# Ending the projection 24 score groups ahead of the attention, with block 0 mixed among them

## The edit

Six things: `RATE` goes from 1.34 to 1.26, so that fewer groups are done per product and 24 of them are left when the projection ends; the halo tiles (1, 10) and (1, 11) are projected ahead of the last own tile (1, 9), which then releases the last four units; the ones in the V staging tiles, multiplied by `vld` for the halo tiles, are set back to 1.0 for tile (1, 9); all four token tiles of block 0 are mixed, normalized, cast and transposed from `lead`, one half mix each `PER` = 3 steps, all in PSUM pair 3; VectorE's part of a mix becomes a token of its own, `mxe`, one step behind TensorE's `mix` there; and block 0's sums before LN1 are made in the x1 tiles themselves instead of in `zb1` and `zb2`.

```diff
-RATE, HOLD = 1.34, 30
-LEAD, PER, NSPLIT = 3, 3, 4
+RATE, HOLD = 1.26, 30
+LEAD, PER, NSPLIT = 2, 3, 4
...
-XSEQ = [(0, n) for n in range(2, 10)] + [(1, n) for n in range(2, 12)] + [(0, n) for n in range(4, 10)]
+XSEQ = [(0, n) for n in range(2, 10)] + [(1, n) for n in (2, 3, 4, 5, 6, 7, 8, 10, 11, 9)] + [(0, n) for n in range(4, 10)]
...
-                if i < NKV and (c, n) in ((0, 7), (1, 3), (1, 7), (1, 11)) and k == (11 if n <= 9 else 7):
+                if i < NKV and (c, n) in ((0, 7), (1, 3), (1, 7), (1, 9)) and k == 11:
                     self.defer(4, "more")
...
-        self.lead += [(LEAD, ("done1",)), (LEAD, ("ssq", 0))]
-        for half in range(2):
-            self.take("mix", 0, 0, half, pair=3)
-            self.lead.append((LEAD + 1 + 2 * half, ("mix", 0, 0, half)))
-        self.lead += [(LEAD + 4, ("ap1", 0, 0)), (LEAD + 4, ("xl2", 0, 3)), (LEAD + 4, ("wr5",))]
-        for half in range(2):
-            self.take("mix", 0, 1, half)
-            self.lead.append((LEAD + 5 + half, ("mix", 0, 1, half)))
-        self.lead += [(LEAD + 6, ("ap1", 0, 1))]
+        self.lead += [(LEAD, ("ssq", 0)), (LEAD + 1, ("done1", "D"))]
+        for tt in range(4):
+            for half in range(2):
+                self.take("mix", 0, tt, half, pair=3)
+                at = LEAD + 1 + PER * (2 * tt + half)
+                self.lead += [(at, ("mix", 0, tt, half)), (at + 1, ("mxe", 0, tt, half))]
+            self.lead.append((at + 3, ("ap1", 0, tt)))
+            self.lead += [(at + 7 if tt < 3 else at + 4, (op, 0, tt)) for op in ("cast", "tr")]
+            if tt == 0:
+                self.lead += [(at + 2, ("xl2", 0, 3)), (at + 6, ("done1", "A"))]
+        self.lead.append((at + 4, ("wr5",)))
         self.lead.sort(key=lambda it: it[0])
-        for tt in range(4):
-            if tt > 1:
-                self.mix(0, tt)
-                tl.append(("ap1", 0, tt))
-            tl.append(("cast", 0, tt))
-            tl.append(("tr", 0, tt))
...
+def z_of(tb, tt, x1, zb1):
+    return x1[tt] if tb == 0 else zb1
...
-                    if k > (1 if tb else 2):
-                        w.wait_ge(s_a1n, k - (1 if tb else 2))
-                    if k == 2:
-                        w.wait_ge(s_pv, NG)
+                    zb = z_of(tb, tt, x1, zb1)
+                    if tb:
+                        w.wait_ge(s_a1n, k - 1)
+                    elif tt == 2:
+                        w.wait_ge(s_ym, n_ym)
...
+                        if n == 10:
+                            e.tensor_scalar(out=v_ones(j), in0=v_ones(j), scalar1=vld[:, 0:1], scalar2=None, op0=ALU.mult).then_inc(s_ved, 1)
+                        else:
+                            e.memset(v_ones(j), 1.0).then_inc(s_ved, 1)
```

More of the change, by code:

```diff
@@ L137, in tile_steps @@
                     yield
-        if 8 <= i < 16 or i >= NKV:
+        if c == 1 and n < 10 or i >= NKV:
             yield from self.conv_steps(i)
@@ L199, in proj_steps @@
                     self.tl.append(("p2", ("sq", 0)))
-                if k in (5, 16) and 8 <= i < 16 or k in (3, 6) and NKV <= i <= NKV + 2:
+                if k in (5, 16) and c == 1 and n < 10 or k in (3, 6) and NKV <= i <= NKV + 2:
                     self.tl.append(("wguc", self.nwgu))
                     self.nwgu += 1
-                if i < NKV and (c, n) in ((0, 7), (1, 3), (1, 7), (1, 11)) and k == (11 if n <= 9 else 7):
+                if i < NKV and (c, n) in ((0, 7), (1, 3), (1, 7), (1, 9)) and k == 11:
                     self.defer(4, "more")
@@ L354, in count @@
         self.gb_use = {p: k for k, p in enumerate(p for p in evacs if prods[p][0] == "gb")}
-        self.v_edit = tally(prods[p][1:4] for p in evacs if prods[p][0] == "v" and prods[p][1:3] == (1, 10))
+        self.v_edit = tally(prods[p][1:4] for p in evacs if prods[p][0] == "v" and prods[p][1:3] in ((1, 10), (1, 9)))
         self.vm, self.vm_use, nuse = {}, {}, [0] * 4
@@ L429, in mix @@
             self.tl.append(("mix", tb, tt, half))
+            self.tl.append(("mxe", tb, tt, half))
     def mix_late(self, tb, tt):
@@ L695, in build_nc @@
     x2 = [t[:] for t in (x2a, x2b, x2c)]
-    zbs = [zb1, zb2]
     x1 = [t[:] for t in (x1a, x1c, x1d, x1e, x1f, x1g, x1h)]
@@ L998, in tokens @@
             def tokens(t):
-                if t[0] == "done1":
+                if t == ("done1", "A"):
                     w.wait_ge(s_evD, len(P1.evD))
@@ L1153, in tokens @@
             def tokens(t):
-                if t[0] == "done1":
+                if t == ("done1", "D"):
                     w.wait_ge(s_prod, len(prods))
                     w.wait_ge(s_evA, len(P1.evA))
-                    w.wait_ge(s_ym, n_ym)
                 elif t[0] == "sq" and t[1] == 0:
@@ L1169, in tokens @@
                     e.tensor_scalar(out=rs[tb % 2][:], in0=pp[u][:, 0, 0:8], scalar1=ALPHA * ALPHA / 512.0, scalar2=LN_EPS * ALPHA * ALPHA, op0=ALU.mult, op1=ALU.add).then_inc(s_rsv, 1)
-                elif t[0] == "mix":
+                elif t[0] == "mxe":
                     tb, tt, half = t[1:]
@@ L1179, in tokens @@
                     si = mix_slot(tb, tt)
-                    zb = zbs[si]
-                    if k > (1 if tb else 2):
-                        w.wait_ge(s_a1n, k - (1 if tb else 2))
-                    if k == 2:
-                        w.wait_ge(s_pv, NG)
+                    zb = z_of(tb, tt, x1, zb1)
[3 more added lines that the diff above has]
+                        w.wait_ge(s_ym, n_ym)
                     w.wait_ge(s_mmx, 2 * kk - 1)
@@ L1294, in _ @@
                         w.wait_ge(s_init, 2 + j)
-                        e.tensor_scalar(out=v_ones(j), in0=v_ones(j), scalar1=vld[:, 0:1], scalar2=None, op0=ALU.mult).then_inc(s_ved, 1)
+                        if n == 10:
+                            e.tensor_scalar(out=v_ones(j), in0=v_ones(j), scalar1=vld[:, 0:1], scalar2=None, op0=ALU.mult).then_inc(s_ved, 1)
+                        else:
+                            e.memset(v_ones(j), 1.0).then_inc(s_ved, 1)
                     if P1.ev_eng[p] != "D":
@@ L1423, in tokens @@
                     e.tensor_tensor(out=rs[tb % 2][:], in0=rs[tb % 2][:], in1=mhalf[:], op=ALU.pow).then_inc(s_rs, 1)
-                elif t[0] == "st2" or t[0] == "mix" and t[3] == 1:
-                    si = mix_slot(*t[1:3]) if t[0] == "mix" else 1
-                    w.wait_ge(s_sc0, st_no[("mix" if t[0] == "mix" else "dn",) + t[1:3]])
+                elif t[0] == "st2" or t[0] == "mxe" and t[3] == 1:
+                    si = mix_slot(*t[1:3]) if t[0] == "mxe" else 1
+                    w.wait_ge(s_sc0, st_no[("mix" if t[0] == "mxe" else "dn",) + t[1:3]])
                     e.tensor_tensor(out=sc[si][:, 1:2], in0=sc[si][:, 0:1], in1=mhalf[:, 0:1], op=ALU.pow).then_inc(s_sc1, 1)
```

## What the kernel has to compute

```python
p = x @ w_in                                   # q | k | v | u | gate_b | gate_c, 512 columns each
attn = mixed_dilated_attention(q, k, v)        # (window, dilation) = (128,1), (512,4), (2048,16), ALiBi,
                                               # the three combined by softmax(lse)
conv = gate_b * conv3_centred(gate_c * u)      # depthwise, width 3
mix  = concat(rms(attn) * g_attn, rms(conv) * g_conv) @ w_o
x = LN1(alpha * x + mix)
x = LN2(alpha * x + (silu(x @ w_gate) * (x @ w_up)) @ w_down)
```

## Where the time went without the edit

| | before |
|---|---|
| median of 3 runs | 3201.75 us (3194.91 to 3273.34) |
| profiled execution, its own time | 3197.16 us |
| its span, slowest core (all cores) | 3195.6 us (3174.8 to 3195.6) |
| TensorE busy | 3086.9 us, 97% |
| VectorE busy | 1541.7 us, 48% |
| ScalarE busy | 966.1 us, 30% |
| GpSimd busy | 1150.7 us, 36% |
| granted TensorE clock, mean of the slowest core | 0.990 |

### One profiled run, no edit

One profiled execution on the slowest core, in us unless ns is written; L12 is line 12 of the kernel. 1 busy time (PEld: TensorE's weight loads), 2 busy tenths in 40 slices (PEclk: granted clock), 3 DMA queues, 4 the chain that ended last, 5 costly groups with the idle time before them and its releaser, 6 DMA issues.

```text
span 3195.6 us, 53682 instructions; the slowest of 8 cores (3174.8 to 3195.6 us)
## 1 busy us (share of the span) xinstructions
PE 3086.9 (97%) x18688; PEld 1504.9 (47%) x18688; DVE 1541.7 (48%) x2301; ACT 966.1 (30%) x1277; POOL 1150.7 (36%) x791
## 2 busy tenths in 40 slices
PE   7999999999898879999999999999999999999998
PEld 3445555555455534444444444444444444444443
DVE  2236667676677844344444443343434443434333
ACT  1126677777676611111111111111111111111110
POOL 1302232233255634343442443434424334244230
PEclk9999999999999989999999999999999999999999
DMA  9798787777787763543544435435344354343531
GB/s 191 132 217 193 168 188 175 193 198 191 175 209 186 187 180 99 182 140 109 173 124 145 146 96 182 144 113 165 116 161 138 104 173 145 114 164 108 175 110 68
DMA packets 364181, 493.28 MB, mean 154 GB/s; under 512 B 174224, under 2 KB 288912, under 8 KB 361488
## 3 DMA queue, kind: packets, MB, share of 16 engines
q1 hardware_dynamic: 228224, 355.81, 35.8%
q0 software_dynamic: 53088, 81.33, 13.6%
q10 hardware_dynamic: 82608, 52.71, 6.8%
HBM read 433.19 MB, written 99.61 MB: 167 GB/s over the span
## 4 chain that ended last, share of the span: by engine, by line
PE 89%; DMA 4%; ACT 2%; DVE 2%; issue 2%; SPq 1%; POOL 0%; ACTq 0%; DVEq 0%; POOLq 0%; another core or an unknown queue 0%
PE ps L887 38%; PE ps L899 19%; PE ps L931 13%; PE ps L860 7%; PE ps L989 5%; PE ps L927 3%; PE ps L959 3%; DMA a_Vt<-vs 2%; DMA a_win<-w_in 1%; ACT a_PT L1100 1%; ACT a_acc L1108 1%; DVE a_acc L1353 0%; SPq L1577 0%; PE ps L847 0%; DMA a_st<-w_o 0%
## 5 line engine op out<-in xcount | busy, mean ns | idle before, releaser
L931 PE MATMUL ps<-a_xT,a_win 128*128 128x512 bf16 x2624 | 609.0, 382 | 29.0 <-ACT a_xT L1037 15.5
L887 PE MATMUL ps<-c_x1T,a_win 128*128 128x512 bf16 (+1 forms) x2816 | 620.4, 377 | 0.0
L887 PE MATMUL ps<-c_x1T,c_wr 128*128 128x512 bf16 (+1 forms) x2784 | 613.8, 377 | 0.0
L1031 ACT ACTIVATE c_sg<-ps 128x512 f32<-128x512 f32 x352 | 210.0, 597 | 1251.8 <-PE ps L887 1251.4
L1225 DVE TENSOR_TENSOR c_hTlo<-ps,c_sg 128x512 bf16<-128x512 f32 x320 | 221.1, 691 | 738.1 <-PE ps L887 726.1
L1100 ACT ACTIVATE a_PT<-ps 128x1024 bf16<-128x1024 f32 x384 | 387.3, 1023 | 134.2 <-PE ps L959 118.9
L887 PEld LDWEIGHTS ps<-c_x1T,a_win 128*128 128x128 bf16 x2816 | 273.6, 98 | 326.8
L887 PEld LDWEIGHTS ps<-c_x1T,c_wr 128*128 128x128 bf16 x2784 | 270.6, 98 | 323.0
L931 PEld LDWEIGHTS ps<-a_xT,a_win 128*128 128x128 bf16 x2624 | 251.8, 98 | 314.0 <-issue 45.8
L1343 DVE TENSOR_TENSOR a_PT<-a_PT,a_et 128x1024 bf16<-128x1024 bf16 x384 | 315.4, 835 | 163.8 <-ACT a_PT L1100 160.9
L1427 POOL TENSOR_TENSOR c_sc<-c_sc,mhalf 128x1 f32<-128x1 f32 x128 | 78.9, 616 | 831.5 <-DVE c_sc L1142 830.9
(11 more groups left out here) (123 smaller groups left out, 2870.4 us busy)
## 6 DMA issues: line engine op xcount, KB each, us to landing
a_win<-wgu SPq DMA_DIRECT2D x176, 512.0 KB, 3.6
c_wr<-wgu SPq DMA_DIRECT2D x174, 512.0 KB, 3.7
a_Vt<-vs SPq DMA_DIRECT2D x256, 192.0 KB, 4.1
yo<-c_ob POOLq DMA_DIRECT2D x63, 512.0 KB, 3.8
a_xT<-xt POOLq DMA_DIRECT2D x23, 1026.0 KB, 14.7
a_Kp<-ks ACTq DMA_DIRECT2D x16, 1024.0 KB, 10.1
a_Vt<-vs SPq DMA_DIRECT2D x64, 240.0 KB, 7.1
vs<-a_vst SPq DMA_DIRECT2D x72, 192.0 KB, 8.9
```

Source lines behind the costliest of these rows:

```text
L887: mm = e.matmul(pp[u][:, g, cols], lhsT=wr[wr_slot(gi)][:, g, k, :], rhs=x1T[:, k, cols], start=k == 0, stop=k == 7, skip_group_check=True)
L931: mm = e.matmul(bank(b)[:, 0:4 if i < 0 else 512], lhsT=win[:, cb, k, j * 128:(j + 1) * 128], rhs=rhs, start=k == 0, stop=k == 7, skip_gro ...
L1031: e.activation(out=sg[f % 2][:], in_=pp[u][:, 0, :], func=AF.Silu).then_inc(s_sg, 1)
```

## On the chip

About level: a run takes 0.36% more time than it did.

| | before | changed |
|---|---|---|
| median of 20 runs each | 3200.02 us | 3208.89 us |
| ratio to before, with its 95% interval | | 1.0036 [1.0020, 1.0051] |
| profiled execution, its own time | 3197.16 us | 3207.10 us |
| its span, slowest core (all cores) | 3195.6 us (3174.8 to 3195.6) | 3205.4 us (3178.1 to 3205.4) |
| TensorE, VectorE, ScalarE, GpSimd busy | 3086.9, 1541.7, 966.1, 1150.7 us | 3094.2, 1562.7, 965.1, 1154.9 us |

What follows compares the result with a forecast made beforehand. Up to 1090 us TensorE was taken to bound the kernel, then VectorE to pace the tail. Gains of 42 us less 20 us given back net 22 us: 3176 us against 3197.16, 8 times in 10 between 3158 and 3194 us.

Steps and rivals of the forecast that it cites:

- The wait of 9.9 us for the last units' K tile: At about 870 us TensorE waits 9.9 us for the last four units' K tile; moving the halo tiles should remove it.
- The bubble of 42 us: TensorE's 9.9 us K wait, plus 25.65 us idle and 6.8 us of low clock from 1090 to 1141 us, all regained.
- 24 groups with the mixing among them take 53 us: After the last product, about 24 groups remain with 64 mixing matmuls as filler; VectorE sets the pace, 53 us in all.
- VectorE's sum: VectorE's work per tail group: multiplication 0.89, a third of a half mix, normalization 0.4, accumulation 0.2; about 2.2 us.
- TensorE idles 17 us in the tail, and 3 us more go to the clock: In the 53 us tail TensorE's own work is 36 us, so 17 us idle, perhaps 3 us to a lower clock.
- the prediction's own formula: Low clock's cost as busy time times one minus granted clock: 25.35 * (1 - 0.73) = 6.8 us, 1090 to 1141 us.
- Phase 2 goes on behind the tail as before: Unstated assumption about the work after the attention tail: the prediction gives it no term and no size.
- The named way to the other side: GpSimd's normalization slows VectorE, in-order queues make exponentials wait for casts; tail 95 us, about 3215 us; over 2% slower: 0.02.

## Review

### Why the prediction was wrong

The prediction was 3176 us, 21 us faster than before, between 3158 and 3194; the measured ratio is 1.0036 [1.0020, 1.0051] and the median 3208.89 us. The main cause: 22 additional score groups now run behind the projection's last product. While products filled TensorE they cost 0.9 us each (an estimate); with the groups held back alone and nothing put among them, they cost 2.1 us each, 46.7 us longer from the last product to the first gate/up matmul. That is 26 us lost, and the mixing that the change puts among them hides only 21 us of its own. On top of that the first loads for block 1, which need the last attention output, now come 14.6 us after the first gate/up matmul instead of 15.7 us ahead of it, and cost 9 us there. That eats the one part that pays, 8.5 us of a wait for keys: 26.1 - 21.1 + 8.9 - 8.5 is 5.4 us, of 5.8 us measured in the mean of the cores (9.8 us on the slowest one).

- **The wait of 9.9 us for the last units' K tile goes.** Right: it is gone on every core, and with the halo tiles moved alone the kernel took 0.9968 [0.9948, 0.9988] of the time before. But the halo tiles are not what removes it here. With fewer groups per product and the halo tiles in their old order it was gone on every core as well, and the last product came at 1052.8 us against the changed kernel's 1053.2 us: the two measures pay once, not twice.
- **The bubble of 42 us, with that wait, is taken away.** Half right. TensorE's 16.2 us for the transposed x1 of block 0 are 0.3 us. But the idle time and the low clock were counted as gained in full, and put against a tail whose length was mis-sized.
- **24 groups with the mixing among them take 53 us, at VectorE's pace of 2.2 us a group.** This is the step that failed, by size: from the last product to the first gate/up matmul it took 74.6 us in the mean of the cores, 21.6 us more. VectorE's sum itself was short: on the slowest core it was busy 60.63 of 75 us, with twelve At products, 13.6 us, where eight with 9.8 us were counted, 6.1 us of accumulations where 0.2 us a group, 4.8 us, was put, and the normalizing of block 0's rows (0.81 us for each of three token tiles) not counted at all. Other parts were measured by leaving something out. With GpSimd's LN1 weights left out it took 7.1 us less: GpSimd's two passes of 2.65 us per token tile hold up VectorE's At products and multiplications (3.43 us for a pair, 2.72 us for one that takes 0.69 us alone), and the accumulation behind them, for which TensorE once waited 9.4 us (5.2 us with those passes left out). With the end of the projection's convolution spread over the groups it took 4.6 us less: ScalarE's queue had held exponentials behind a store that waited for GpSimd's convolution, 6.6 us at once. The times were then 0.9995 [0.9977, 1.0013] and 0.9997 [0.9972, 1.0022] of the kernel before, more won than the tails show, by amounts that the intervals leave open. The two were not tried together, and the other 10 us of the tail are not split by a run. The pace was taken as VectorE's alone, but without any mixing the bare groups already took 46.7 us for 22 (40 us without that one wait, which stands there too), with ScalarE busy 28.4 of 37 us, VectorE 20.4 and TensorE's scores waiting 22 us in all for exponentials, at a granted clock of 0.78.
- **TensorE idles 17 us in the tail, and 3 us more go to the clock.** Too little by the same step. In 75 us of the changed kernel TensorE worked 47.71 us at a granted clock of 0.80, so 27 us were idle, and by the prediction's own formula 47.71 * (1 - 0.80) = 9.5 us of the busy time went to the clock.
- **Phase 2 goes on behind the tail as before.** This was not said but assumed, and it is the step that was left out. The load of block 1's attention needs the store of the last unit's output. Before, it was done under the slow mixing. Now the gate and up products of block 0 begin right with the attention's end, that store is issued 11.2 us and the loads 14.6 us behind the first of them, and the stretch to block 1's first mix takes 43.3 instead of 34.4 us. ScalarE's square of block 1, ahead of the first SiLU in its queue, is where it is seen (TensorE waits 9.5 us), but moving it did not help: with the squares behind four products the wait stood at the sums of squares (9.3 us), with both behind more products at a weight tile (11.3 us), and the stretch stayed at 42.6 and 43.0 us. In the changed kernel the two loads take 4.5 and 6.0 us, near the 4.0 and 4.9 us of the kernel before, so there it is their lateness and not crowding; with the squares moved they took 9.9 and 11.5 us, and with the weights issued ahead of them too 16.3 and 17.4 us, at a stretch of 39.5 us. So what is won by order is in good part lost again to crowded loads; whether an earlier store, say one split in parts, would give the 9 us back was not tried.
- **The named way to the other side.** The price was GpSimd slowing VectorE and ScalarE's queue holding up exponentials, for a tail of 95 us and 3215 us. Both mechanisms are there, worth 7.1 and 4.6 us and not 40; the loss came from them, the bare groups' pace and the loads together. The range left no room for a small loss.

The Trainium skill, in "SBUF — State Buffer", section "SBUF: two separate sides", calls the port pair that VectorE and GpSimd share "an exclusive lock, not a bandwidth split", and says that of a VectorE operation with two SBUF inputs and a GpSimd operation that reads SBUF the one that starts first has it for its whole length. The trace agrees: a multiplication of two SBUF tiles took 2.72 us beside GpSimd's pass and 0.69 us alone, and the passes with one input in PSUM took 0.75 us either way.

### What to carry to other kernels

Work that is held back from a busy stage is not free filler for the next gap: price it by what it costs on its own (here 2.1 us a group and not 0.9), from a stretch where it runs alone, and only then count what it hides. When a bubble is closed at a stage's border, list the loads that had been made during the bubble and ask when they now can be issued, and what shares the queues with them. Test the parts of such a change one by one: here the new order of the halo tiles alone was worth 0.3%, and beside the lower rate, which removes the same wait, nothing.

### What the runs showed of the hardware

- Beside GpSimd passes over two SBUF tiles (2.65 us), a VectorE operation with two SBUF inputs that started after them ended only behind them (2.72 us for 0.69). The half mix's passes with one input in PSUM did not change: 0.75 us in the 16 cases inside a GpSimd pass and in the 48 others, over the 8 cores. GpSimd's passes took 2.65 us there and 2.35 us in the median of the kernel.
- The same load of 512 KB took 4.0 us from issue to landing in the kernel before, 4.5 us in the changed kernel, where it was issued ahead of the weights, and 16.3 us where it was issued behind them, with 15 transfers of its size asked for in 20 us.
- In a tail where TensorE was busy 22.4 of 37 us in short pieces the granted clock was 0.78 in the mean, in one where it worked 49.25 of 50 us it was 1.00.
